# Nine gate slots of attention with a 512-column operand, their parts added on GpSimd and tanh one gate later

**Profile.** One profiled execution on the slowest core, in us unless ns is written; L12 is line 12 of the kernel. 1 busy time (PEld: TensorE's weight loads), 2 busy tenths in 40 slices (PEclk: granted clock), 3 DMA queues, 4 the chain that ended last, 5 costly groups with the idle time before them and its releaser, 6 DMA issues.

```text
span 2084.8 us, 27724 instructions
## 1 busy us (share of the span) xinstructions
PE 2052.2 (98%) x11591; PEld 1781.0 (85%) x11591; DVE 1516.4 (73%) x1677; ACT 1035.6 (50%) x1200; POOL 151.5 (7%) x78
## 2 busy tenths in 40 slices
PE   7999999999999999999999999999999999999998
PEld 6998888899978889878888988888888889778887
DVE  5878799786979767565766797666876666566665
ACT  4564565556556544454533575334653443455432
POOL 2001012030101204000000000000000004000000
PEclk9999999999999999999999999999999999999999
DMA  7544565574445555555655646655456556455662
GB/s 258 175 137 162 163 208 185 167 227 130 156 160 187 190 195 182 178 168 175 214 190 182 207 162 200 204 196 140 154 190 214 186 185 202 149 182 182 205 199 101
DMA packets 244725, 377.71 MB, mean 181 GB/s; under 512 B 14085, under 2 KB 179194, under 8 KB 244602
## 3 DMA queue, kind: packets, MB, share of 16 engines
q1 hardware_dynamic: 244314, 374.90, 54.6%
q10 hardware_dynamic: 288, 1.05, 0.1%
HBM read 374.87 MB, written 1.05 MB: 180 GB/s over the span
## 4 chain that ended last, share of the span: by engine, by line
PE 88%; DVE 6%; ACT 2%; DVEq 2%; DMA 1%; issue 0%; SPq 0%; ACTq 0%
PE bank L728 45%; PE acc L728 41%; DVE slot_lo L1947 2%; PE bank L726 2%; DVEq L1942 2%; ACT slot_hi L1458 1%; DMA slot<-in_w_in 1%; PE acc L726 0%; DVE arena L2021 0%; DVE arena L2178 0%; DVE arena L2634 0%; SPq L590 0%; DVE arena L2330 0%; ACT arena L1453 0%; DVE arena L1406 0%
## 5 line engine op out<-in xcount | busy, mean ns | idle before, releaser
L1947 DVE TENSOR_TENSOR slot_lo<-slot,slot_hi 128x2048 fp32r<-128x2048 f32 (+1 forms) x344 | 795.8, 2320 | 293.1 <-ACT slot_hi L1458 291.9
L1458 ACT ACTIVATE slot_hi<-slot 128x2048 fp32r<-128x2048 f32 (+1 forms) x344 | 652.1, 1904 | 442.9 <-DMA slot<-in_mlp_w 312.5
L728 PE MATMUL acc<-slot_hi,split 128*128 128x512 f32 (+1 forms) x2236 | 703.8, 389 | 2.7 <-DVE split L2645 1.4
L728 PE MATMUL bank<-split,slot_hi 128*128 128x512 f32 (+1 forms) x2652 | 589.0, 348 | 7.1 <-DVE arena L2320 6.9
L728 PEld LDWEIGHTS bank<-split,slot_hi 128*128 128x128 f32 x2652 | 456.4, 191 | 62.3 <-issue 8.6
L728 PEld LDWEIGHTS acc<-slot_hi,split 128*128 128x128 f32 x2236 | 418.3, 188 | 88.1 <-DVE split L2645 1.9
L728 PE MATMUL acc<-slot_lo,split 128*128 128x512 f32 (+1 forms) x1118 | 433.2, 388 | 0.0
L728 PE MATMUL bank<-split,slot_lo 128*128 128x256 f32 x2094 | 372.8, 283 | 0.0
L728 PEld LDWEIGHTS bank<-split,slot_lo 128*128 128x128 f32 x2094 | 317.3, 191 | 15.1
L728 PEld LDWEIGHTS acc<-slot_lo,split 128*128 128x128 f32 x1118 | 210.5, 188 | 39.6 <-issue 1.0
L728 PE MATMUL bank<-slot_hi,split 128*128 128x512 f32 (+1 forms) x804 | 226.9, 390 | 3.3 <-ACT split L1476 2.5
(11 more groups left out here) (230 smaller groups left out, 1457.8 us busy)
## 6 DMA issues: line engine op xcount, KB each, us to landing
slot<-in_mlp_w SPq DMA_DIRECT2D x128, 1024.0 KB, 5.2
slot<-in_ret_w_in SPq DMA_DIRECT2D x48, 1024.0 KB, 5.1
slot<-in_w_up SPq DMA_DIRECT2D x40, 1024.0 KB, 5.1
slot<-in_w_in SPq DMA_DIRECT2D x38, 1024.0 KB, 5.3
slot<-in_w_down SPq DMA_DIRECT2D x22, 1024.0 KB, 4.8
slot<-in_ret_w_o SPq DMA_DIRECT2D x16, 1024.0 KB, 4.9
slot<-in_lru_w_in SPq DMA_DIRECT2D x10, 1024.0 KB, 5.3
slot<-in_w_out SPq DMA_DIRECT2D x8, 1024.0 KB, 4.9
```

What stands on the lines that cost most here:

```text
L728: i = nc.tensor.matmul(o, w, m, start=start, stop=stop)
L1458: A(whi[u.r][:, 0:u.cols], raw[u.r][:, 0:u.cols], ACT.Copy).then_inc(slot_hi[u.r], 1)
L1947: TTO(wlo[u.r][:, 0:u.cols], raw[u.r][:, 0:u.cols], f32(whi[u.r][:, 0:u.cols]), ALU.subtract)\
```

**Old kernel.**

| | before |
|---|---|
| median of 3 runs, us (lowest to highest) | 2087.11 (2086.47 to 2087.61) |
| the profiled execution: time, us | 2086.57 |
| the profiled execution: span, us | 2084.8 |
| TensorE matmul busy | 2052.2 us (98%) |
| TensorE weight load busy | 1781.0 us (85%) |
| VectorE busy | 1516.4 us (73%) |
| ScalarE busy | 1035.6 us (50%) |
| GpSimd busy | 151.5 us (7%) |
| TensorE on the chain that ended last | 88% |
| granted TensorE clock, mean | 0.998 |

**Task.**

```python
h = rms_norm(x, attn_norm[i])
proj = h @ w_in[i]                       # 256 x 1024 by 1024 x 5376
qa, ka, va, qb, kb, vb, qc, kc, vc, gates = split(proj)   # gates: 3 x 1024 columns
...                                      # three kinds of attention give ya, yb, yc
merged = sigmoid(gate_a) * (ya @ w_pa) + sigmoid(gate_b) * (yb @ w_pb) + sigmoid(gate_c) * (yc @ w_pc)
x = x + merged @ w_out[i]
```

**Patch.** Gates 3 to 11 no longer call `two_tiles`. They call `two_sums`, which was there already for another stage: for each half j of the slot's 256 columns, the high part of the weights meets both token parts (high and low) as one operand of 512 columns, and the low part of the weights meets the high token part in 256 columns. A gate fills two banks, in each of which two halves remain to be added.

```diff
             for n in ns:
                 slot(f"w_in{L}", [9 + n])
-                bank(f"g{L}", [n])
+                bank(f"g{L}", [n] if n < 3 else [(n, 0), (n, 1)])
...
+        def gate_sums(n):
+
+            return tab[:, 0:D].rearrange("p (a s) -> p a s", a=2) if n % 2 else xn[:, :, 0:512]
...
                     for n in ns:
-                        two_tiles(slots[f"w_in{L}", 9 + n], banks[f"g{L}", n])
+                        if n < 3:
+                            two_tiles(slots[f"w_in{L}", 9 + n], banks[f"g{L}", n])
+                        else:
+                            two_sums(slots[f"w_in{L}", 9 + n], [banks[f"g{L}", (n, j)] for j in range(2)])
...
                 def gate(n):
+                    if n > 2:
+                        for j in range(2):
+                            u = banks[f"g{L}", (n, j)]
+                            full(act, u)
+                            copy(gate_sums(n)[:, j, :], bank[u.r][:, :], u)
+                        return
...
+                def gate_out(n):
+                    act.wait_ge(V["gate_summed"], L * 9 + n - 2)
+                    A(gat[:, 2 * n:2 * n + 2, :], gat[:, 2 * n:2 * n + 2, :], ACT.Tanh, scale=0.5).then_inc(V["gate_out"], 1)
...
                 gate(4)
+                gate_out(3)
                 gate_split(8)
+                turned(0)
                 gate(5)
-                turned(0)
+                gate_out(4)
                 gate_split(9)
                 softmax(1)
                 y_high(0)
                 gate(6)
+                gate_out(5)
                 gate_split(10)
+                turned(1)
                 gate(7)
-                turned(1)
+                gate_out(6)
                 gate_split(11)
                 softmax(2)
                 y_high(1)
                 gate(8)
+                gate_out(7)
                 weights.through(slots[f"w_p{L}", 0])
+                turned(2)
                 gate(9)
-                turned(2)
+                gate_out(8)
                 softmax(3)
                 y_high(2)
                 softmax(4)
+                gate_out(9)
+                gate(10)
                 weights.through(slots[f"w_p{L}", 1])
-                gate(10)
-                gate(11)
                 turned(3)
                 turned(4)
+                gate(11)
+                gate_out(10)
                 weights.through(slots[f"w_p{L}", 2])
+                gate_out(11)
...
-                evacuated(dve, banks[f"g{L}", 11])
+                dve.wait_ge(V["gate_out"], L * 9 + 7)
...
                 def gated_last(f):
 
+                    dve.wait_ge(V["gate_out"], L * 9 + 9)
...
+                for n in range(3, 12):
+                    for j in range(2):
+                        evacuated(pool, banks[f"g{L}", (n, j)])
+                    TTO(gat[:, 2 * n:2 * n + 2, :], gate_sums(n)[:, :, 0:S], gate_sums(n)[:, :, S:2 * S], ALU.add)\
+                        .then_inc(V["gate_summed"], 1)
```

More of the change, by code:

```diff
@@ L475, in build @@
         bank_read = [sem(f"bank_read{r}") for r in range(NBANK)]
-        names = ("ident_loaded loaded gain_loaded pos_loaded x_loaded0 x_loaded1 rows_loaded grows_loaded tok_loaded zeroed angles_ready softplus_in softplus_exp lam_in lam_exp "
+        names = ("gate_summed gate_out ident_loaded loaded gain_loaded pos_loaded x_loaded0 x_loaded1 rows_loaded grows_loaded tok_loaded zeroed angles_ready softplus_in softplus_exp lam_in lam_exp "
                  "x_squared var_ready std_ready xn_ready qk_squared qk_var qk_std c_scaled roped_ab roped_c "
```

**Outcome.** The edit cost 0.55% of the run time.

| | before | after |
|---|---|---|
| median, us (lowest to highest) | 2086.84 (2086.47 to 2087.61), 4 runs | 2099.27 (2096.24 to 2100.45), 4 runs |
| ratio after to before, 95% interval | | 1.0055 (1.0043 to 1.0067) |
| the profiled execution: time, us | 2086.57 | 2100.45 |
| the profiled execution: span, us | 2084.8 | 2098.7 |
| GpSimd busy, us | 151.5 | 178.2 |

The kernel became slower by 0.55%, 11.5 us (9.0 to 14.0); the medians lie 12.4 us apart. TensorE issues 288 matmuls fewer, and yet the span is 13.9 us longer.

A forecast was written before the change was run, and what follows sets the result against it. The prediction took TensorE to bound this stretch: 2087.1 us, less 2.9 of matmul saving, plus 6.6 of waits for score banks and 0.7 for GpSimd's sums and VectorE's chain, gives 2091.5 us, range 2085 to 2097.

The forecast's parts named there:

- 2087.1 - 2.9 + 6.6 + 0.7: Whole kernel: time before, less matmul saving, plus waits for score banks, plus delay by GpSimd, giving 2091.5 us.
- The saving per slot: TensorE's gate matmuls: a changed slot takes 5.55 us against 5.76, 0.21 us less; seven slots in two layers count, 2.9 us.
- the wait for VectorE's differences: After slots 10 and 11 TensorE waits for VectorE's differences, ready at 156.84 us, so those slots' saving gains nothing.
- The wait for the banks: TensorE waits for score banks ScalarE empties late: 0.8 us in groups 0 and 1, 1.7 in group 2, 6.6 in all.
- the estimate from ScalarE's rows: After a pair's second gate: probability copies from 0.4 us, 0.4 each, then two bank copies of 0.5; banks free at 3.05.
- GpSimd's sums: Sums of about 1.2 us each, off the path, may hold up VectorE's last softmax chain, say 0.4 us per layer.
- The likeliest rival: Scores' bank wait hides under the wait for VectorE's chain: about 2085 us; chances 0.40 same, 0.12 faster.

**Why the prediction was wrong.**

The direction was right, the mechanism of the main cause was right, and the size was not: 2091.5 us was forecast, 2085 to 2097, and 2099.27 us was measured. In short: the main cause of the slowdown is the new order of ScalarE's copies. ScalarE copies four transposed probabilities before the second gate of each pair, and the next scores need that gate's banks. With that order alone put back, the changed kernel is within 0.12% of the kernel before (1.0012, 1.0002 to 1.0021) in place of 0.55%; with that order alone put into the kernel before, it becomes slower by 0.29% (0.18% to 0.40%). Two changed kernels that differ in that order alone, both with GpSimd's sum of gate 10 postponed, took 2097.91 and 2088.48 us on one chip.

The step that failed is the sum, "2087.1 - 2.9 + 6.6 + 0.7": the saving of the matmuls, the waits for the banks and the delay by GpSimd, each for two layers. Two of its terms were too small, and it had no term for TensorE's clock. Per layer it gives 1.5 us saved and 3.3 + 0.4 lost, 2.2 us in all (of twice 0.4 it carries 0.7). The traces show 1.3 saved and about 4.5 + 1.3 lost, which is nearly all of the 4.7 us by which each of the two layers became longer.

- *The saving per slot, forecast 0.21 us.* Measured 0.18: a half slot takes 2.79 us from start to start, a slot 5.58 in place of 5.76. Seven slots a layer would be 1.3 us, against 1.5 in the sum. The saving of gates 3 to 5 ended in a new wait of 0.3 us for the probabilities of group 0, and that of gates 10 and 11 in the wait for VectorE's differences, as forecast. With the order put back and the overlap with GpSimd taken away, the ratio was 1.0004 (0.9995 to 1.0014): no gain that the times can show is left of the operand; in its profile each layer's attention is 0.6 us shorter.
- *The wait for the banks, forecast 0.8, 0.8 and 1.7 us per layer.* TensorE stood idle 1.0, 1.0 and 1.8 us for ScalarE in layer 0. To this comes about 0.2 us at each wait that the idle time doesn't show: with the order alone put into the kernel before, 2.3 us of waits moved the end of the softmax chain by 2.8 us. So 3.3 us in the sum stands against about 4.5. The mechanism was right; the estimate from ScalarE's rows was 0.1 to 0.2 us short at each wait, and the rest is what idle time doesn't show.
- *GpSimd's sums, forecast 0.4 us per layer.* The sum of gate 10 met the last softmax chain: a VectorE operation on 128 x 4 elements took 1.24 us in place of 0.23, and 0.23 again when the sum was made to wait for the chain. The sum of gate 4 stretched the scaling of group 0's probabilities from 1.83 to 2.66 us. The first made VectorE's chain 1.0 us longer, the second made TensorE wait 0.3 us, together 1.3 us per layer. The Trainium skill, SBUF — State Buffer, "Who interferes with whom", says that VectorE and GpSimd share a port pair, that a VectorE instruction with two SBUF inputs contends with a GpSimd instruction that reads SBUF, and that the one that issues second blocks until the first has finished. The trace agrees for the operations with two tensors as inputs: the scaling began while the sum of gate 4 had still 1.0 us to run and took 0.8 us longer; and the postponed sum, issued behind a subtraction of 2.29 us, took 3.25 us in place of 1.29. The small operation has one tensor and a column of scalars as inputs, and of this kind that sentence doesn't speak; it ended at 160.18 us, as the sum ended at 160.15, but why it was held is not shown.
- *The clock, not in the forecast.* In the profiled run the granted clock fell to 0.50, 1.2 GHz, after the 1.6 us wait at layer 0's last softmax, and to the next transposes 18.2 us passed where 15.1 had; a second stretch near 245 us cost 1.2 us more. That is 4.3 of the profiled 13.9 us. In layer 1 a wait of the same length brought no fall. The forecast counted each wait at its idle time and no more.

The likeliest rival, that the banks' wait would hide under the wait for VectorE's chain (2085 us), did not come true because the banks' wait of group 2 lies ahead of that chain: the scores that start it came 1.8 us late, and the chain behind them moved as a whole.

Left open: which of the waits brings the clock down in a run that isn't profiled. The mean clock of the four runs after was 0.995, 0.995, 0.995 and 0.996, against 0.996 to 0.999 in runs of the kernel before, but it shows no place. The wait of 1.6 us at the last softmax is the likeliest: with ScalarE's order put back and this wait left, the mean clock of ten runs was 0.993 to 0.998; with GpSimd's sum postponed too, which leaves 0.6 us of it, it was 0.996 to 0.998.

**What to carry to other kernels.**

When a change gives a stage more buffers of a ring, look up for each what the next use of that buffer is and when the engine that empties it gets there in its own program: two copies moved behind four others cost TensorE more here than the faster matmuls brought. A bank that the next step needs is to be emptied first, and work that is only needed later goes behind it. Small operations on a critical chain are worth a look too, when another engine gets new work at the same time: 1.3 us of work on GpSimd made an operation of 0.23 us take 1.24.

**What the runs showed of the hardware.**

- The cost of an idle gap can come twice. After a wait of 1.6 us, with 24 matmuls of 64 columns soon behind it, the granted clock went to 0.50; TensorE then issued 25 matmuls in 5 us, where 43 to 44 is the pace at 1.00. In the kernel before the same matmuls follow a wait of 0.6 us, and the clock stays at 1.00. The same program does not always do it: with the order put back, six of ten runs had a mean clock of 0.998 (2087.57 to 2089.01 us) and four had 0.993 to 0.996 (2090.78 to 2095.14 us). And the place moves: with the sum postponed, the profile has the fall at 145 to 150 us, after the wait of 1.8 us, and none after the last softmax of layer 0, where no wait is left.
- The Trainium skill, TensorE: Matmul & The Clock Gate, "What's actually happening", says that the engine has two clock states, 1.2 and 2.4 GHz, that the lower one is the default, and that activity releases it. The trace agrees on the two levels: a stretch of 5 us wholly in a fall shows 0.50, one in which a fall begins or ends a value between (0.84 and 0.98 after the last softmax), and the others 1.00. That the lower one is the default isn't shown: the profile of the kernel before has 1.00 in its first 5 us, in which TensorE issued no matmul.
